# Reciprocal square roots of the RWKV mixer: a GpSimd power in place of ScalarE's root and VectorE's reciprocal

### Which function is being tuned?

```python
def rwkv_mixer(u, s0, P, l):
    ...
    kk = hs(k * f('rwkv_k_k'))
    kk = kk * lax.rsqrt(jnp.sum(kk * kk, axis=-1, keepdims=True) + 1e-12)
    ...
    for d in range(2):
        ...
        yd, Sd = rwkv_scan(rh, hs(decay), kd, vh, kk, hs(a), s0[:, d], reverse=(d == 1))
        ys.append(yd)
        ...
    y = ys[0] + ys[1]
    mean = jnp.mean(y, axis=-1, keepdims=True)
    var = jnp.mean(jnp.square(y - mean), axis=-1, keepdims=True)
    yn = ((y - mean) * lax.rsqrt(var + GN_EPS)).reshape(b, n, D_RWKV) * f('rwkv_ln_g') + f('rwkv_ln_b')
    out = (yn + (bonuses[0] + bonuses[1]).reshape(b, n, D_RWKV)) * g
```

### What was edited?

Both places did the same in the kernel before: VectorE adds the small constant, ScalarE takes the root (and loads the table for it), VectorE takes the reciprocal and goes on. Now GpSimd raises the sum to the power -0.5 in one `tensor_tensor` with `ALU.pow`, whose second operand is a broadcast column of -0.5; this is the helper `power`, which the kernel already uses for the RMS norms. The semaphores keep their places: the key norm is released by `rw_ns` and says `rw_rs`, the group norm by `rw_vs` and says `rw_vr`. The helper itself is unchanged:

```diff
--- before.py
+++ after.py
@@ -79,7 +79,7 @@
 COL_NG = ROWS_P
 COL_B = COL_NG + 4 * KT
 COLS = COL_B + 6 * KT
-VSTEPS, FSTEPS = 74, 27
+VSTEPS, FSTEPS = 74, 25
 BARS = 9
 
 
@@ -486,8 +486,6 @@
                         e = act.activation(aa[d], bank[2][:, d * 256:(d + 1) * 256], ACT.Sigmoid,
                                            bias=dyn(col, f + (COL_A0 + 4 * d), 1))
                     e.then_inc(rw_aa, 1)
-                    act.wait_ge(rw_ns, it + 1)
-                    act.activation(ksq[:], nrm[:], ACT.Sqrt).then_inc(rw_rs, 1)
                     act.wait_ge(rw_VS, it + 1)
                     act.activation(Vt[:], bank[3][:, 0:256].rearrange("p (g c) -> p g c", g=2), ACT.Copy).then_inc(rw_Vt, 1)
 
@@ -534,8 +532,6 @@
                                       STs[:, d]).then_inc(st_out, 16)
                     act.wait_ge(rw_yc, it + 1)
                     act.activation(yy[1], yy[0], ACT.Square).then_inc(rw_y2, 1)
-                    act.wait_ge(rw_vs, it + 1)
-                    act.activation(yy[3], yy[2], ACT.Sqrt).then_inc(rw_vr, 1)
                     act.wait_ge(rw_o, it + 1)
                     act.activation(actH[:, bass.ds(f + 12, 1), :], yy[0].unsqueeze(1), ACT.Copy).then_inc(rw_hi, 1)
                     act.wait_ge(st_out, it * 32 + 32)
@@ -678,6 +674,10 @@
                     settle(pool)
                     for d in range(2):
                         pool.tensor_copy(X[:, d, :, 0:HALF], unit)
+                    pool.wait_ge(rw_ns, it + 1)
+                    power(ksq[:].rearrange("p g t -> p (g t)"), nrm[:].rearrange("p g t -> p (g t)")).then_inc(rw_rs, 1)
+                    pool.wait_ge(rw_rs, it + 1)
+                    settle(pool)
 
                     for d in range(2):
                         pool.wait_ge(rw_mA, it * 2 + (d + 1))
@@ -707,6 +707,9 @@
                                                con[:, bass.ds(v * HALF + C_LV, HALF)].unsqueeze(1).broadcast_to([P, 4, HALF]),
                                                ALU.mult).then_inc(lv_C, 1)
                     pool.wait_ge(lv_C, it * (2 * LEVELS) + 2 * LEVELS)
+                    pool.wait_ge(rw_vs, it + 1)
+                    power(yy[3], yy[2]).then_inc(rw_vr, 1)
+                    pool.wait_ge(rw_vr, it + 1)
                     settle(pool)
                 phase_end(pool, "pool", l, 4)
                 phase_end(pool, "pool", l, 5)
@@ -1317,7 +1320,6 @@
                     for d in range(2):
                         R.mark(TT(kd[:, d], kd[:, d], k_, ALU.mult))
                     dve.wait_ge(rw_rs, it + 1)
-                    R.step(dve.reciprocal(ksq[:], ksq[:]))
                     R.step(TT(kk[:], kk[:], ksq[:], ALU.mult))
                     for d in range(2):
                         R.mark(TT(flat(be[:, d]), flat(kk[:]), aa[d], ALU.mult))
@@ -1405,7 +1407,6 @@
                     dve.wait_ge(rw_var, it + 1)
                     TS(y2, bank[2][:, 256:512], GN_EPS, None, ALU.add).then_inc(rw_vs, 1)
                     dve.wait_ge(rw_vr, it + 1)
-                    R.step(dve.reciprocal(y3, y3))
                     R.step(TT(y0, y0, y3, ALU.mult))
                     R.step(TS(y0, y0, dyn(col, f + COL_LG, 1), dyn(col, f + COL_LB, 1), ALU.mult, ALU.add))
                     R.step(TT(y0, y0, flat(nrm[:]), ALU.add))
```

### What did one profiled run look like?

The page is one execution under the profiler, slowest core; times in us unless marked ns, Lnnn a source line. Parts: engine busy times, 40 slices in busy tenths (PEclk is TensorE's granted clock), DMA queues, the critical chain, the costliest instruction groups (busy, mean ns, idle before and its releaser), DMA issues.

```text
span 3527.9 us, 51011 instructions
## 1 busy us (share of the span) xinstructions
PE 3048.2 (86%) x17315; PEld 2478.3 (70%) x17315; DVE 2112.1 (60%) x2561; ACT 1470.5 (42%) x1761; POOL 273.1 (8%) x209
## 2 busy tenths in 40 slices
PE   6899477777989999999868994777779899999997
PEld 4688365566868888888756883655568688888886
DVE  6744676766465555555577445776754655555554
ACT  5543354444434344444254443444434344344342
POOL 1000132212000000000010001232120000000000
PEclk8899788888989999999978996888889999999998
DMA  8665153444536666666476660544445466666662
GB/s 290 231 193 164 45 180 132 143 146 165 186 114 189 188 187 189 187 188 190 144 238 223 192 181 8 191 144 141 140 163 177 132 186 189 190 185 190 188 186 102
DMA packets 317177, 599.51 MB, mean 170 GB/s; under 512 B 23184, under 2 KB 29288, under 8 KB 316584
## 3 DMA queue, kind: packets, MB, share of 16 engines
q1 hardware_dynamic: 309488, 592.90, 53.4%
q10 hardware_dynamic: 7608, 5.60, 0.5%
HBM read 595.28 MB, written 3.15 MB: 170 GB/s over the span
## 4 chain that ended last, share of the span: by engine, by line
PE 70%; DVE 11%; issue 7%; ACT 5%; DMA 3%; POOL 2%; ACTq 1%; DVEq 1%; SPq 0%; POOLq 0%
PE bank L725 69%; DVE loW L1108 3%; ACT hiW L371 3%; DMA rawW<-in_w_ada 2%; POOL CT L706 1%; PE bank L1011 1%; DVE xs L1181 1%; DVE tf L1162 1%; DVEq L281 1%; DVE AE L1347 1%; DVE rows L1382 0%; DVE sigaa L1408 0%; DMA rawW<-in_w_in 0%; DVE ksq L1320 0%; ACT pr L446 0%
## 5 line engine op out<-in xcount | busy, mean ns | idle before, releaser
L1108 DVE TENSOR_TENSOR loW<-rawW,hiW 128x1024 fp32r<-128x1024 f32 x1136 | 1384.1, 1236 | 1071.6 <-ACT hiW L371 1066.1
L371 ACT ACTIVATE hiW<-rawW 128x1024 fp32r<-128x1024 f32 x1136 | 1170.5, 1049 | 1512.9 <-PE bank L725 1451.6
L725 PE MATMUL bank<-hiW,actH 128*128 128x512 f32 (+1 forms) x2304 | 897.2, 389 | 13.0 <-POOLq L281 12.9
L725 PE MATMUL bank<-loW,actH 128*128 128x512 f32 (+1 forms) x2304 | 893.8, 388 | 0.0
L725 PE MATMUL bank<-hiW,actL 128*128 128x512 f32 (+1 forms) x2304 | 893.6, 388 | 0.0
L725 PEld LDWEIGHTS bank<-hiW,actH 128*128 128x128 f32 x2304 | 436.0, 189 | 101.9 <-issue 14.1
L725 PEld LDWEIGHTS bank<-hiW,actL 128*128 128x128 f32 x2304 | 435.5, 189 | 89.0
L725 PEld LDWEIGHTS bank<-loW,actH 128*128 128x128 f32 x2304 | 436.1, 189 | 87.9
L725 PE MATMUL bank<-hiW,csR 128*128 128x512 f32 x768 | 348.1, 453 | 69.2 <-DVE loW L1108 66.1
L725 PE MATMUL bank<-loW,csR 128*128 128x512 f32 x768 | 329.3, 429 | 0.0
L725 PE MATMUL bank<-hiW,ffH 128*128 128x512 f32 x704 | 281.8, 400 | 3.2 <-DVE ffL L1438 3.2
(11 more groups left out here) (244 smaller groups left out, 2288.5 us busy)
## 6 DMA issues: line engine op xcount, KB each, us to landing
rawW<-in_w_ada SPq DMA_DIRECT2D x384, 512.0 KB, 5.2
rawW<-in_w_gate SPq DMA_DIRECT2D x176, 512.0 KB, 3.6
rawW<-in_w_up SPq DMA_DIRECT2D x176, 512.0 KB, 3.6
rawW<-in_w_down SPq DMA_DIRECT2D x176, 512.0 KB, 3.6
rawW<-in_w_in SPq DMA_DIRECT2D x144, 512.0 KB, 3.6
rawW<-in_w_out SPq DMA_DIRECT2D x64, 512.0 KB, 3.6
rawW<-in_w_in SPq DMA_DIRECT2D x16, 160.0 KB, 2.3
x<-in_x_prompt SPq DMA_DIRECT2D x1, 1024.0 KB, 6.9
```

The lines of the kernel that those rows point to most:

```text
L371: act.activation(hiW[:, c % LEAD, :, 0:width], rawW[:, c % SLOTS, :, 0:width], ACT.Copy).then_inc(hi_ready, 1)
L725: return pe.matmul(out, a, b, start=start, stop=stop, skip_group_check=True)
L1108: TT(loW[:, s, :, 0:width], rawW[:, s, :, 0:width], hiW[:, c % LEAD, :, 0:width].bitcast(F32), ALU.subtract).then_inc(lo_ready, 1)
```

### How long did it take before?

| | |
|---|---|
| time, median of 3 | 3528.84 us |
| span of the profiled execution | 3527.9 us |
| busy PE / VectorE / ScalarE / GpSimd | 3048.2 / 2112.1 / 1470.5 / 273.1 us |
| chain that ended last | PE 70%, DVE 11%, issue 7%, ACT 5%, DMA 3%, POOL 2% |
| one turn of the mixer loop in the first layer | about 439.7 to 549.7 us of the span |
| granted clock 448 to 460 us, 543 to 551 us | 0.90, 0.69 of full speed |
| PE busy 448 to 460 us, 543 to 551 us | 7.86 us, 0.70 us |

### What did the forecast say?

The prediction took a dependent chain through both roots to bound each turn of the mixer loop. It summed 3529 + 614 (powers, eight turns) + 8 (TensorE's clock) = 4151 us, between 4085 and 4235 us.

### Did it help?

The kernel now needs 17.6% more time.

The kernel after takes 4149.52 us (median of 4 runs, 4148.25 to 4152.89) against 3528.65 us before (median of 4, 3528.09 to 3530.64): a ratio of 1.1758, 95% interval 1.1741 to 1.1775. It is 621 us slower. The profiled execution spans 4146.6 us, 618.7 us more than the 3527.9 us of before.

A forecast was written before the change was run, and what follows sets the result against it.

The forecast's parts named there:

- The price of the power: GpSimd's power over 256 columns at both norms: 159 ns a column, 41.1 us each if the price stays linear.
- The prediction's other end: Power at both norms runs like GpSimd's ordinary work, under a microsecond; 3.0 us a turn saved, 3505 us; chance 2 in 100.
- nothing can fill the wait: At both norms no other engine's work could end later: 37.7 and 39.0 us more, 76.7 us a turn, 614 us.
- What was removed: Sum to product, with ScalarE's root, table load and VectorE's reciprocal: 3.6 us at the key norm, 2.3 us at the group norm.
- TensorE's clock: After idling some 38 us at a time, TensorE likely runs its next matmuls at the lower clock: about 1 us a turn, 8 us.

### Why was the prediction right, with one step wrong?

The main cause is the arithmetic of GpSimd's power. One such instruction on a tile of 128 partitions by 256 float32 takes 41.12 us, there are two on the dependent chain of each turn of the mixer, and there are eight turns. In the traces the step from the sum to the product that uses the root grew from 3.61 to 41.24 us at the key norm and from 2.27 to 41.32 us at the group norm: 301.0 + 312.3 = 613.3 us of the 618.7 by which the span grew.

- **The price of the power.** The prediction drew a line through the kernel's own two powers (2 columns 0.70 us, 20 columns 3.56 us) out to 256 columns, thirteen times further than it had points, and had 41.1 us. Measured were 41.12 us. With 128 columns a power took 20.75 us, so four widths lie on one line of 159 ns a column. With a multiplication in place of the power, in the same instruction form and at the same two places, the instruction took 0.61 us and the kernel 3509.68 us, 0.6% less than before: it is the arithmetic, not GpSimd as such and not handing over to it. The prediction's other end, at 2 in 100, was that a power over 256 columns takes under a microsecond like GpSimd's ordinary work, for 3505 us; the multiplication shows what that would have given. The Trainium skill, GPSIMD Engine Reference, section Performance versus the Vector engine, has 4497 ns for a two-input addition over 2048 columns; 256 columns of that make an estimate of 0.56 us. This case's 0.61 us for the multiplication lies near it, and the power is far outside that class of work: about 100 times as much per column, as from 128 to 256 columns the multiplication goes from 0.40 to 0.61 us and the power from 20.75 to 41.12.

- **Both places lie on the chain, and nothing can fill the wait.** Forecast were 37.7 and 39.0 us more a turn; measured are 37.6 and 39.0. VectorE idles 38.95 us and 41.31 us with GpSimd named as what ended it. With the key norm's power alone and the group norm as before, the kernel took 3831.3 us (one run), and the key norm's step cost the same as with both. A power of 20.74 us, added to each turn of the kernel before where GpSimd idled some 39 us, left the time at a ratio of 0.9998 (0.9988 to 1.0007): a busy GpSimd cost nothing there, only one that is waited for.

- **What was removed was worth little.** The prediction took away 3.6 and 2.3 us a turn, root, table load and reciprocal together, and the steps before measure 3.61 and 2.27. In the trace before, the key norm's root on ScalarE was done at 449.69 us, before VectorE was through with its other work at 450.8 us, so that root and table load cost nothing there, while the reciprocal of 1.74 us did. The Trainium skill, ScalarE: Activation LUTs, section What it computes, says to take VectorE's reciprocal followed by a root on ScalarE. The kernel before has that pair in the other order; its trace shows 0.42 us for the root and 1.74 us for the reciprocal of these 256 columns, against 41.1 us for the power.

- **The wrong step: TensorE's clock.** The prediction allowed 8 us, about 1 us a turn, because TensorE stands idle for 38 us at a time and would come back at the lower clock. The first products after the wait did run slower. A turn begins this stretch with four groups of eight products. These are the first and the fourth of the first turn, before and then after, from TensorE's timeline:

```profile
455.33 1.13 PE L725 MATMUL bank<-KR,be 64*128 64x256 f32 x8 [2.55 <-DVE be L1332]
...
460.79 2.08 PE L725 MATMUL bank<-KR,ga 64*128 64x256 f32 x8 [2.37 <-DVE AE L1347]
```

```profile
494.25 2.08 PE L728 MATMUL bank<-KR,be 64*128 64x256 f32 x8 [39.00 <-DVE be L1334]
...
499.71 1.13 PE L728 MATMUL bank<-KR,ga 64*128 64x256 f32 x8 [0.43 <-DVE AE L1349]
```

  The first group takes 2.08 us after 39 us of idle time, for 1.13 us before. But the fourth took 2.08 us before and takes 1.13 us now. The granted clock over these groups, before and then after, shows why. Columns: stretch, its length, busy us and number of instructions of PE, of its weight loads, of DVE, ACT and POOL, granted clock as a share of full speed, share of the DMA engines, GB/s.

```profile
455.30:460.70 5.40, 3.09 (x24) 2.23 (x24) 5.40 (x11) 2.22 (x3) 0.00 (x0) 1.00 0.46 169
460.70:464.10 3.40, 3.31 (x11) 2.38 (x12) 2.24 (x4) 0.00 (x0) 0.79 (x2) 0.50 0.00 0
```

```profile
494.20:498.70 4.50, 4.45 (x22) 3.58 (x24) 4.50 (x9) 0.00 (x0) 0.00 (x0) 0.50 0.00 0
498.70:508.90 10.20, 7.14 (x46) 5.29 (x43) 9.96 (x17) 2.49 (x3) 4.54 (x8) 1.00 0.32 104
```

  The clock has two levels, 1.2 and 2.4 GHz, which are the 0.50 and the 1.00 here. After the long wait TensorE works its first 4.5 us at the lower one, and that takes the place of a dip of 3.4 us that all but one of the turns before had within 12 us of the product. In sum of the eight turns, the stretch from the key norm's product to the first copy of the scan's output took 703.2 us before and 708.4 after, which looks like the step put right. The other kernels speak against it: with a 39 us wait at the key norm alone it took 702.6 us, with powers on half of the columns, and waits of 20 us, 699.7 us, and with multiplications in place of the powers and no such wait at all 710.4 us. Nor do the 5.2 us lie at the wait. Five of the eight turns after are longer by 0.5 to 1.7 us, 6.0 us together, and in these five the clock is at 0.50 for 6.8 us some 30 us behind the key norm's product, where it was so for 3.4 us in every turn before. The row of the last turn after:

```profile
3144.00:3150.80 6.80, 5.87 (x83) 5.56 (x84) 1.57 (x3) 0.38 (x1) 2.19 (x3) 0.50 0.09 36
```

  The kernel with multiplications has the same dip of 6.8 us in four of its turns, and these took 89.5 to 90.5 us. What sets the place and the length of a dip was not separated here. The term of 8 us came within 3 us of the 5.2 by luck: its reason, a price of having been idle that each wait adds, is not borne out by these turns.

- **The sum.** 4151 us was forecast, 614 us of it for the powers and 8 for the clock. Measured were 4149.52 us, and in the trace 613.3 us at the two steps, 5.2 in the stretch between them and 0.2 elsewhere. Without the term for the clock the forecast would have been 4143 us.

### What carries over to other kernels?

Before an operation moves to another engine, look up what that operation costs there by the column, in the kernel's own trace: two widths of it gave 41.1 us where 41.12 was measured. A power on GpSimd is fit for statistics of a few columns (0.70 us for 2) and not for a full tile that a chain waits for. A cheap-looking change of engine is judged by the step of the chain, not by the busy time that it takes off the others: VectorE and ScalarE were relieved of 51 us here and the kernel lost 621.

### What did the runs show of the hardware?

- GpSimd's float32 power costs 159 ns a column at 20, 128 and 256 columns, with no discount for width, the same for a tile of ones as for real sums; a multiplication of the same form takes 0.40 us at 128 columns and 0.61 us at 256.
- Two operations of VectorE (128x256, one multiply-add with a column each) took 1.11 us together in place of 0.73 where a multiplication of 0.61 us began on GpSimd beside them, and 1.11 us as well where the power of 41.1 us began beside them. VectorE's next operations, still beside the power, took their usual 0.41 and 0.76 us.
- The granted clock of one and the same stretch of matmuls, from the key norm's product to the first copy of the scan's output, lay between 0.85 and 0.90 from turn to turn and kernel to kernel, and its length between 86.5 and 90.5 us. In the kernel with multiplications in place of the powers a turn at 0.90 took 86.5 us and one at 0.87 took 90.5:

```profile
451.50:538.00 86.50, 69.62 (x816) 57.59 (x816) 62.53 (x85) 37.40 (x51) 25.82 (x18) 0.90 0.58 194
...
664.50:755.00 90.50, 72.21 (x812) 59.41 (x812) 62.59 (x84) 37.38 (x51) 25.65 (x18) 0.87 0.54 185
```

  TensorE's busy time in that turn is 2.6 us longer and VectorE's is unchanged.
